# Order of a head's score matmuls on the two halves of the PE array

**Profile.** One profiled execution on the slowest core, in us unless ns is written; L12 is line 12 of the kernel. 1 busy time (PEld: TensorE's weight loads), 2 busy tenths in 40 slices (PEclk: granted clock), 3 DMA queues, 4 the chain that ended last, 5 costly groups with the idle time before them and its releaser, 6 DMA issues.

```text
span 750.8 us, 10241 instructions
## 1 busy us (share of the span) xinstructions
PE 740.1 (99%) x3848; PEld 619.1 (82%) x3848; DVE 508.3 (68%) x963; ACT 364.4 (49%) x641; POOL 44.9 (6%) x47
## 2 busy tenths in 40 slices
PE   7999999999999999999999999999999999999996
PEld 6878888888888888888888888888888888888885
DVE  5679989776667873546652677656666567556687
ACT  7634631266667664642233665433544345334455
POOL 0100000000000100000001000011000200020014
PEclk9999999999999999999999999999999999999999
DMA  7673439932224431326329663788277925795322
GB/s 249 197 191 103 127 107 155 198 101 72 71 71 133 150 112 53 112 65 227 104 85 254 142 139 89 194 252 191 56 164 247 205 86 113 206 261 137 76 49 112
DMA packets 99777, 106.19 MB, mean 141 GB/s; under 512 B 10556, under 2 KB 68848, under 8 KB 98704
## 3 DMA queue, kind: packets, MB, share of 16 engines
q1 hardware_dynamic: 93392, 87.05, 40.4%
q0 software_dynamic: 5504, 16.78, 12.1%
q10 hardware_dynamic: 832, 1.71, 0.9%
HBM read 89.70 MB, written 5.34 MB: 127 GB/s over the span
## 4 chain that ended last, share of the span: by engine, by line
PE 95%; DVE 2%; issue 1%; ACT 1%; DMA 0%; ACTq 0%; DVEq 0%
PE ps L1776 28%; PE ps L1778 28%; PE ps L1777 28%; PE ps L2098 3%; PE ps L2071 2%; PE ps L2088 1%; PE ps L1852 1%; DVE w_lo L1567 1%; PE ps L1990 1%; PE ps L1974 1%; DVE x L1616 1%; PE ps L1951 0%; PE ps L1994 0%; DMA mixA<-in_x 0%; PE ps L1869 0%
## 5 line engine op out<-in xcount | busy, mean ns | idle before, releaser
L1776 PE MATMUL ps<-hT_hi,w_hi 128*128 128x512 f32 x380 | 149.3, 393 | 0.0
L1778 PE MATMUL ps<-hT_hi,w_lo 128*128 128x512 f32 x380 | 148.1, 390 | 0.0
L1777 PE MATMUL ps<-hT_lo,w_hi 128*128 128x512 f32 x380 | 148.0, 389 | 0.0
L1776 PE MATMUL ps<-w_hi,hT_hi 128*128 128x512 f32 x288 | 113.8, 395 | 1.2 <-DVE hT_lo L1106 1.2
L1778 PE MATMUL ps<-w_hi,hT_lo 128*128 128x512 f32 x288 | 112.3, 390 | 0.0
L1777 PE MATMUL ps<-w_lo,hT_hi 128*128 128x512 f32 x288 | 112.1, 389 | 0.0
L1567 DVE TENSOR_TENSOR w_lo<-raw,w_hi 128x1024 fp32r<-128x1024 f32 x78 | 95.6, 1235 | 22.4 <-ACT w_hi L949 21.1
L949 ACT ACTIVATE w_hi<-raw 128x1024 fp32r<-128x1024 f32 x78 | 81.7, 1052 | 56.2 <-PE ps L1778 56.2
L687 ACT ACTIVATE w_hi<-raw 128x1024 fp32r<-128x1024 f32 x62 | 64.1, 1057 | 55.7 <-PE ps L1778 54.6
L1776 PE MATMUL ps<-w_hi,fa_hi 128*128 128x512 f32 x224 | 87.1, 389 | 0.0
L1777 PE MATMUL ps<-w_lo,fa_hi 128*128 128x512 f32 x224 | 87.1, 389 | 0.0
(11 more groups left out here) (282 smaller groups left out, 1035.5 us busy)
## 6 DMA issues: line engine op xcount, KB each, us to landing
raw<-in_w SPq DMA_DIRECT2D x64, 512.0 KB, 4.7
raw<-in_w_in SPq DMA_DIRECT2D x44, 512.0 KB, 5.3
raw<-raw POOLq DMA_DIRECT2D x8, 1024.0 KB, 7.0
raw<-in_w_glu SPq DMA_DIRECT2D x8, 512.0 KB, 3.9
raw<-in_w_out SPq DMA_DIRECT2D x8, 512.0 KB, 3.9
T_w<-in_w SPq DMA_DIRECT2D x8, 512.0 KB, 7.1
T_w<-in_w POOLq DMA_DIRECT2D x8, 512.0 KB, 8.3
raw<-in_w POOLq DMA_DIRECT2D x8, 512.0 KB, 7.0
```

The source lines that it names most:

```text
L1776: nc.tensor.matmul(dst, a_hi, b_hi, start=start, stop=False)
L1777: nc.tensor.matmul(dst, a_hi, b_lo, start=False, stop=False)
L1778: return nc.tensor.matmul(dst, a_lo, b_hi, start=False, stop=stop)
```

**Timings so far.**

- median of 3 runs: 752.76 us
- profiled execution: 752.63 us, of which span 750.8 us
- PE busy: 740.1 us (99%)
- DVE busy: 508.3 us (68%)
- ACT busy: 364.4 us (49%)
- granted TensorE clock, mean: 0.998

**Task.**

```
def one_block(args):
    q_blk, i = args
    q_pos = i * Q_BLOCK + jnp.arange(Q_BLOCK)
    rel = q_pos[:, None] - k_pos[None, :]
    bias = rel_bias[t5_bucket(rel)].astype(jnp.float32).transpose(2, 0, 1)
    s = jnp.einsum('bhmqd,bhmkd->bhmqk', q_blk, k).astype(jnp.float32) * scale
    s = s + bias[None, :, None]
    s = jnp.where((rel >= 0)[None, None, None], s, -jnp.inf)
    p = jax.nn.softmax(s, axis=-1)
    w = p[:, :, 0] - lam * p[:, :, 1]
    return jnp.einsum('bhqk,bhkv->bhqv', w.astype(v.dtype), v)
```

**Patch.** The last 18 entries of `SCORE_ORDER` are put in another order. In the new table the two maps alternate throughout, tile 3's first pair stands ahead of tile 0's matmuls, and its other two pairs behind them; tile 1's map 1 is issued beside tile 0's map 0. No matmul is added, removed or resized, and the waits and signals stay attached to the same entries.

```
-                   (1, 0, 0), (0, 1, 0), (0, 1, 1), (1, 0, 1), (0, 1, 2), (1, 0, 2),
-                   (3, 1, 0), (0, 0, 0), (0, 0, 1), (3, 1, 1), (0, 0, 2), (3, 0, 0), (3, 1, 2),
-                   (3, 0, 1), (1, 1, 0), (1, 1, 1), (3, 0, 2), (1, 1, 2))
+                   (1, 0, 0), (0, 1, 0), (1, 0, 1), (0, 1, 1), (1, 0, 2), (0, 1, 2),
+                   (3, 0, 0), (3, 1, 0),
+                   (1, 1, 0), (0, 0, 0), (1, 1, 1), (0, 0, 1), (1, 1, 2), (0, 0, 2),
+                   (3, 0, 1), (3, 1, 1), (3, 0, 2), (3, 1, 2))
```

**Predicted.** TensorE's own instruction stream was taken as the bound. One bare weight load per head, 0.095 us times 8, added 0.76 us, the other terms nothing: 753.5 us at the median, range 752.6 to 754.4.

**After the run.** Change in run time: +0.12%.

The changed kernel takes 753.46 us (median of 22 runs, 753.21 to 753.80), the kernel before in the same session 752.62 us (22 runs). The ratio is 1.0012, 95% interval 1.0006 to 1.0017: 0.84 us more, a small difference, but one that the interval keeps clear of nothing. The forecast was 753.5 us, with 752.6 to 754.4 around it.

What follows compares the result with a forecast made beforehand.

Steps and rivals of the forecast that it cites:

- What bounds the kernel: Whole kernel: TensorE's own instruction stream sets the time, busy 740.1 of 750.8 us; only eight short issue gaps in attention.
- No loss in the old order: Last twelve score matmuls: both array halves already full, back to back, 1.05 us; unlike neighbours cost nothing.
- The order of the first group: Tiles 1 and 0, first group: alternating parts leaves each half the same matmuls; change of nothing.
- the evened ends: Last twelve: halves end together instead of 0.04 us apart; at most a few hundredths, taken as nothing.
- The wait on first_map: (1,1,0) waits for (1,0,2), leaving one weight load bare: 0.095 us per head, +0.76 us over eight.
- Rival B: At (1,1,0), the wait is hidden under (3,1,0): -0.02 to +0.03 per head, 752.6 to 753.0 us; chance 0.17.
- D: Both 512s retire before the waiting load of (1,1,0) goes: 0.315 per head, 755.3 us; chance 0.09.
- the gap after the 512s' loads: Sign in the changed profile: some 0.2 us between the 512s' loads and (1,1,0)'s load, on all eight heads.
- The wait on y_copied: Before (3,1,0): copy ends at 220.45, load goes at about 220.60 in either order; 0.15 us slack, costs nothing.
- The late read of VectorE: Tile 0: signal follows program order, so VectorE starts 0.22 us later in the head; costs nothing.
- The cover: Tile 0's weights done at 223.85, turned at 228.77: 4.9 us that hide VectorE's later start.
- rival E: VectorE's later start reaches TensorE at copy or turn: 0.22 us per head, 754.5 us; chance 0.04.

Runs made afterwards that it cites:

- no pair ahead: Changed kernel with tile 3's first pair moved behind tile 0's and tile 1's last group: 755.41 us against 752.71 for the kernel before.
- the first group alone: Kernel before with only entries 7 to 12 (tile 1's map 0, tile 0's map 1) alternating: 752.78 us against 752.71.
- two pairs: Changed kernel with tile 3's second pair also moved ahead of (1,1,0): 752.79 us against 752.71 for the kernel before.
- the late signal: Kernel before, score order untouched, tile 0's signal given only with the head's last matmul: 753.21 us against 752.71.
- the narrow last order: Kernel before reordered so (0,1,2) and (0,0,2) close each head, tile 0's signal at the head's end: 751.78 us against 751.73.
- the block experiment: Kernel before with entries 7 to 12 in blocks by half, tile 1's three then tile 0's three: 751.64 us against 751.73.

**Why the prediction was right.**

**What bounds the kernel.** Right: TensorE's stream. What the heads and the stretches between them grew by in the traces came out in the medians: 0.78 and 0.84 us for the change, 2.68 and 2.70 with no pair ahead. One reading was incomplete: besides the eight gaps the wait list has four more put down to "issue", 0.7 us in all, at line 1990; they are there after the change too.

**No loss in the old order.** Right: both halves were full. The order of the first group does nothing, shown alone and in blocks; and with like pairs but a covered wait the head takes 2.115 to 2.118 us, less than before only by what the evened ends can give. But full halves did not mean that no order is shorter: what the last slot of a half costs was not asked, and with a 128 in it the head takes 2.045 to 2.077 us.

**The wait on first_map.** Right in mechanism and size. Forecast: the load 0.05 after (1,0,2) ends; it is 0.056. (1,1,0) was to end 1.58 into the head; it ends at 1.583. The head was to grow by 0.09 to 0.10; it grew by 0.083 to 0.103. The sum was +0.76 us; the scores give 0.71, the medians 0.84. That 753.5 was met to 0.04 is partly luck: the level it started from, 752.76, came out at 752.62 over 22 runs, and 0.07 us fell in stretches that the sum put at nothing. Rival B, the wait hidden, and D, both 512s retired first, would have shown 2.12 and 2.4; the head shows 2.21. The dose of two, one and no pairs, and the first group alone, leave this wait as the cause of the longer heads. One sign was misjudged: the gap after the 512s' loads was to be some 0.2, but the prediction's own starts, 220.60 and 220.93, make it 0.33, and 0.33 came.

**The wait on y_copied.** Right: the copy ends at 220.44 + 0.60 = 221.04, the tile 3 pair's loads go at 221.18.

**The late read of VectorE.** The size is right: forecast 0.22, measured 0.21 later in the head (222.19 less 220.33 against 221.38 less 219.73), and, as forecast, just behind the end of (1,1,2), 221.80 + 0.34 = 222.14. The cover was not. I read 4.9 us at head 4's tile 0 and let it stand for all eight heads. Before the change the shortest gaps from finished weights to their turn are 0.25, head 5's tile 3, and 0.28, head 0's tile 1. The latter:

```profile
154.26 0.48 DVE L1460 SCALAR_TENSOR_TENSOR Pm<-Pm,cfac 128x256 f32<-128x256 f32 x1
...
155.03 0.14 PEld L2088 LDWEIGHTS ps<-ident,Pm 128*128 128x128 f32 x1
```

and after:

```profile
154.70 0.49 DVE L1461 SCALAR_TENSOR_TENSOR Pm<-Pm,cfac 128x256 f32<-128x256 f32 x1
...
155.31 0.14 PEld L2089 LDWEIGHTS ps<-ident,Pm 128*128 128x128 f32 x1
```

0.28 us before, 0.12 after, of which about 0.05 is the least that a release takes. The gap shrank by 0.16 and could have shrunk by 0.07 more. Head 5's tile 3 has 0.43 after, more than before, which no run explains. So the term was nothing, as forecast, but not for the reason given: head 0 got by with less than a tenth to spare, which is luck, and rival E, at 0.22 in every head, had the wrong shape: with a still later signal it bites in two heads first, at 0.33 and 0.16.

**What is open.** Behind heads 1 to 6 the changed kernel loses 0.018 a head, in the first of the 24 projection matmuls: after the first gap between starts, about 0.31 in both, they are 0.224 to 0.236 apart up to the tenth, where before the change they had settled at 0.227 after the sixth. With no pair ahead of the wait it is the same 0.018, with two pairs and with the late signal none in heads 1 to 4, with the narrow last order it is a gain of 0.02. VectorE's phase does not explain it, since the late signal moves that most. That TensorE's sequencer has less of a lead after a wait that empties it would fit, but was not tested.

**What to carry to other kernels.**

A wait of TensorE on its own earlier matmul had no fixed price here: it cost what it left bare. So count the streaming time from the start of the signalling matmul to the wait against that matmul's run plus the release plus the next weight load (here 0.28, 0.06 and about 0.11 us), not the number of instructions. Where the array's halves are fed separately, add up each half's slots before changing who stands beside whom; if both sums equal the measured time, only the ends and the waits are left to win. Cover, the time by which a result is ready before it is needed, has to be read at its thinnest head and tile, not at a typical one.

**What the runs showed of the hardware.**

Half-array matmuls and their loads start past the program order of the other half: in the block experiment (0,1,0) started with (1,0,0), though two more matmuls of the other half stood ahead of it, and the head kept its time. The Trainium skill (TensorE: Matmul & The Clock Gate, "The mechanism") has starts strictly in program order; the measurement decides against that.

The same section has matmuls end strictly in program order too. The ends in the records, which are modelled, don't show it: (0,0,2) ends at 221.16, (3,1,1) ahead of it at 221.33. The signal does come in that order: VectorE's read follows the end of the matmul ahead by 0.05 both before (221.38) and after (222.19, (1,1,2) at 222.14).

A load that waits on a semaphore does hold back the other half too: (0,0,0) had nothing to wait for, and its load went with (1,1,0)'s at 221.53.

A 128-column matmul on a half costs 0.11 us in a stream, about as much as a 256; as the last of its half it ended 0.06 after the one ahead. Moving one per half to the end took 0.05 to 0.08 us off a head of 2.12.
